# Layer 1's attention weights turned by DMA, its gate product moved to GpSimd

**Profiler page.** How to read it: one execution, slowest core, us unless ns; L and a number is a source line. 1 busy time by engine, 2 the same in 40 slices (tenths; PEclk the granted TensorE clock), 3 DMA queues, 4 the chain that set the end, 5 groups by cost and what they waited for, 6 DMA issues and landing times.

```text
span 4082.9 us, 92372 instructions; the slowest of 8 cores (4064.6 to 4082.9 us)
## 1 busy us (share of the span) xinstructions
PE 3006.2 (74%) x25626; PEld 1876.7 (46%) x25960; DVE 2549.8 (62%) x5055; ACT 2420.4 (59%) x4563; POOL 2058.3 (50%) x2658
## 2 busy tenths in 40 slices
PE   4777777768777777766777777776787777777766
PEld 2444455454444444443345544554444444444432
DVE  4444444434789898895544444444358888888893
ACT  3555555563677777773355555556446766666770
POOL 5444444421566676664444444443136666666660
PEclk8988888889999999988899889888888988888979
DMA  5211111114311111105611212222351222220105
GB/s 134 53 32 33 32 30 32 33 20 151 88 32 32 32 32 32 32 17 153 166 35 33 40 35 38 40 40 38 99 144 23 40 40 40 37 34 20 33 6 166
DMA packets 268613, 219.34 MB, mean 54 GB/s; under 512 B 78224, under 2 KB 242704, under 8 KB 268128
## 3 DMA queue, kind: packets, MB, share of 16 engines
q1 hardware_dynamic: 164640, 154.71, 13.0%
q0 software_dynamic: 103488, 58.72, 11.3%
HBM read 171.05 MB, written 101.06 MB: 67 GB/s over the span
## 4 chain that ended last, share of the span: by engine, by line
PE 32%; issue 20%; DVE 18%; POOL 9%; DMA 8%; ACT 8%; DVEq 1%; SPq 1%; POOLq 0%; ACTq 0%
DVE sb_work L1103 8%; PE ps L433 6%; PE ps L496 4%; PE ps L583 4%; PE ps L650 4%; DMA yp<-sb_work 3%; DMA x1p<-sb_work 3%; PE ps L637 3%; PE ps L502 3%; PE ps L550 3%; POOL sb_ss L1151 3%; ACT ps L855 2%; DVE sb_work L1071 2%; PE ps L673 2%; DMA sb_work<-xp 2%
## 5 line engine op out<-in xcount | busy, mean ns | idle before, releaser
L1324 POOL TENSOR_TENSOR sb_work<-sb_work 128x1024 bf16<-128x1024 f32 (+5 forms) x680 | 1105.2, 1632 | 537.5 <-DVE sb_work L1103 510.1
L1103 DVE TENSOR_TENSOR_SCAN sb_work<-ps,sb_work,sb_cf 128x512 f32<-128x512 f32 (+1 forms) x832 | 1011.8, 1266 | 160.6 <-ACT ps L855 123.3
L827 ACT ACTIVATE sb_work<-ps,sb_cf 128x512 bf16<-128x512 f32 (+1 forms) x1024 | 664.4, 663 | 388.1 <-PE ps L550 380.9
L855 ACT ACTIVATE ps<-ps 128x1024 f32<-128x1024 f32 (+5 forms) x680 | 596.1, 877 | 465.3 <-PE ps L637 461.2
L433 PE MATMUL ps<-sb_wi,sb_hT 128*128 128x512 bf16 (+1 forms) x1910 | 648.3, 425 | 17.1 <-issue 6.6
L878 ACT ACTIVATE sb_work<-ps 128x1024 bf16<-128x1024 bf16 (+5 forms) x680 | 583.6, 858 | 34.6 <-PE ps L650 32.2
L583 PE MATMUL ps<-sb_Vb,sb_work 128*128 128x129 bf16 x4352 | 489.3, 236 | 53.5 <-ACT sb_work L827 22.9
L583 PEld LDWEIGHTS ps<-sb_Vb,sb_work 128*128 128x128 bf16 x4352 | 352.0, 106 | 380.8 <-issue 242.4
L550 PE MATMUL ps<-sb_q,sb_kT 128*128 128x128 bf16 x4352 | 473.4, 234 | 0.0
L650 PE MATMUL ps<-sb_c,sb_work 128*128 128x128 bf16 (+1 forms) x4624 | 391.2, 227 | 47.6 <-ACT sb_work L878 29.0
L1103 DVE TENSOR_TENSOR_SCAN sb_work<-ps,sb_cf 128x128 f32<-128x128 f32 (+4 forms) x528 | 393.5, 787 | 40.1 <-ACT ps L855 34.8
(11 more groups left out here) (103 smaller groups left out, 3868.1 us busy)
## 6 DMA issues: line engine op xcount, KB each, us to landing
sb_work<-xp SPq DMA_DIRECT2D x64, 512.0 KB, 4.4
sb_wi<-win POOLq DMA_DIRECT2D x32, 1024.0 KB, 10.5
k0p<-sb_stg SPq DMA_DIRECT2D x128, 128.0 KB, 1.9
v0p<-sb_stg SPq DMA_DIRECT2D x128, 128.0 KB, 1.9
x1p<-sb_work SPq DMA_DIRECT2D x32, 512.0 KB, 5.1
k1p<-sb_stg SPq DMA_DIRECT2D x128, 128.0 KB, 1.9
v1p<-sb_stg SPq DMA_DIRECT2D x128, 128.0 KB, 1.9
sb_work<-x1p SPq DMA_DIRECT2D x32, 512.0 KB, 4.4
```

Of the source, the lines that this page charges most:

```text
L827: ins = act.activation(out=o_, in_=i_, func=AF.Exp, bias=cf[:, F_BT + g * 16 + x["d"]:F_BT + g * 16 + x["d"] + 1])
L855: act.activation(out=z, in_=z, func=AF.Sigmoid, scale=-0.125).then_inc(sem["act_sg"], 1)
L1103: dve.tensor_tensor_scan(out=WW[:nq, h, cc:cc + wd][:, ::-1], data0=PS[:nq, (i % 2) * 2 + h, 0:wd][:, ::-1], data1=m_[:, ::-1], initial=1. ...
L1324: pool.tensor_tensor(out=a16[n % 3][:nq, :, 0:wd], in0=WW[:nq, :, cc + 1:cc + wd + 1], in1=WW[:nq, :, cc:cc + wd], op=ALU.subtract).then_i ...
```

**Old kernel.**

- median of 3 runs: 4079.71 us (4078.2 to 4144.54)
- profiled execution: 4084.93 us
- its span, slowest core: 4082.9 us (cores 4064.6 to 4082.9)
- busy, share of the span: PE 74%, PEld 46%, DVE 62%, ACT 59%, POOL 50%
- granted TensorE clock, mean: 0.902 to 0.905 over the cores
- SyncE's queue (hardware_dynamic): 154.71 MB

**Computes.**

```python
def stick_breaking_core(q, k, v, q_pos, k_pos):
    z = jnp.einsum('bqhd,bkhd->bhqk', q, k) * (DH_B ** -0.5)
    before = k_pos[None, :] < q_pos[:, None]
    log_beta = jax.nn.log_sigmoid(z)
    log_keep = jnp.where(before, log_beta - z, 0.0)
    log_keep_after = lax.cumsum(log_keep, axis=3, reverse=True) - log_keep
    a = jnp.where(before, jnp.exp(log_beta + log_keep_after), 0.0)
    return jnp.einsum('bhqk,bkhd->bqhd', a, v)

def stick_breaking_layer(x, norm_g, w_in, w_out, past_k=None, past_v=None):   # layer 1
    h = rms_norm(x, norm_g)
    q, k, v, gate = jnp.split(h @ w_in, [D_B, 2 * D_B, 3 * D_B], axis=-1)
    ...
    y = (o.reshape(b, s, D_B).astype(x.dtype) * jax.nn.silu(gate)) @ w_out
    return x + y, k, v
```

**Change tried.** TensorE's transposes of the weights and ScalarE's copies of them are gone. GpSimd writes the weights of a run in blocks of 128 keys with both heads side by side, and SyncE's queue turns the whole run with one transposing DMA from SBUF to SBUF; the stores of k and v, which that queue alone carried in this stage, stand between them. There are four buffers for the weights and four for the turned ones (three before), and the values of a run come four runs behind the scores instead of three. Of a finished query tile ScalarE copies the value outputs from PSUM to SBUF, and GpSimd multiplies them with the gate.

```diff
+NA = 4
...
-        a16 = [w16(4136 + 512 * i, 4648 + 512 * i).rearrange("p (h x) -> p h x", h=2) for i in range(3)]
-        aT = [w16(5672 + 512 * i, 6184 + 512 * i) for i in range(3)]
+        a16 = [w16(4136 + 512 * i, 4648 + 512 * i) for i in range(NA)]
+        aT = [w16(6184 + 512 * i, 6696 + 512 * i) for i in range(NA)]
+        ov = [work[:, 8232 + 128 * i:8360 + 128 * i] for i in range(2)]
...
-            def turn1(ph, n, rn):
-                x = rn[n % len(rn)]
-                nq, kw = x["nq"], min(128, x["wd"])
-                pe.wait_ge(sem["pool_df"], C("pool_df", (ph, n)))
-                if n:
-                    pe.wait_ge(sem["act_aT"], C("act_aT", (ph, n - 1)))
-                for kt in range((x["wd"] + 127) // 128):
-                    for h in range(2):
-                        ins = pe.transpose(bank16(BK_T1)[:kw, (kt * 2 + h) * nq:(kt * 2 + h + 1) * nq],
-                                           a16[n % 3][:nq, h, kt * 128:kt * 128 + kw], ident[:nq, :nq])
-                ins.then_inc(sem["pe_T"], 1)
-                C.up("pe_T", (ph, n))
...
-                pe.wait_ge(sem["act_aT"], C("act_aT", (ph, n)))
+                pe.wait_ge(sem["d_aT%d" % (n % NA)], C("d_aT%d" % (n % NA), (ph, n)))
                 if x["first"]:
                     if m >= 2:
-                        pe.wait_ge(sem["dve_oT"], C("dve_oT", (ph, m - 2)))
+                        pe.wait_ge(sem["act_o"], C("act_o", (ph, m - 2)))
...
-                for i in range(NR + 4):
+                for i in range(NR + 5):
                     if i + 1 < NR:
                         scores1(ph, si, i + 1, rn)
-                    if 0 <= i - 2 < NR:
-                        turn1(ph, i - 2, rn)
-                    if 0 <= i - 3 < NR:
-                        values1(ph, si, i - 3, rn)
+                    if 0 <= i - 4 < NR:
+                        values1(ph, si, i - 4, rn)
                     for g, u in end[i]:
...
-                    n = i - 2
-                    if 0 <= n < NR:
+                    n = i - 5
+                    if n >= 0 and rn[n % len(rn)]["last"]:
                         x = rn[n % len(rn)]
-                        nq, kw, nk = x["nq"], min(128, x["wd"]), (x["wd"] + 127) // 128
-                        act.wait_ge(sem["pe_T"], C("pe_T", (ph, n)))
-                        if n >= 3:
-                            act.wait_ge(sem["pe_av"], C("pe_av", (ph, n - 3)))
-                        act.activation(out=aT[n % 3][:kw, :nk * 2 * nq], in_=bank16(BK_T1)[:kw, :nk * 2 * nq],
-                                       func=AF.Copy).then_inc(sem["act_aT"], 1)
-                        C.up("act_aT", (ph, n))
+                        nq, m = x["nq"], n // len(rn) * tiles(si) + x["i"]
+                        act.wait_ge(sem["pe_av"], C("pe_av", (ph, n)))
+                        if m >= 2:
+                            act.wait_ge(sem["pool_o"], C("pool_o", (ph, m - 2)))
+                        for h in range(2):
+                            r0, r1 = h * 64, (h + 1) * 64
+                            ins = act.activation(out=ov[m % 2][r0:r1, 0:nq], in_=PS[r0:r1, BK_AV1 + m % 2, h * nq:(h + 1) * nq],
+                                                 func=AF.Copy)
+                        ins.then_inc(sem["act_o"], 1)
+                        C.up("act_o", (ph, m))
...
-                    n = i - 4
-                    if n >= 0 and rn[n % L]["last"] and n < NR:
-                        g, x = n // L, rn[n % L]
-                        w, nq, q0 = ph * NG + g, x["nq"], x["i"] * 128
-                        m = g * tiles(si) + x["i"]
-                        dve.wait_ge(sem["pe_av"], C("pe_av", (ph, n)))
-                        if x["i"] % 4 == 0:
-                            dve.wait_ge(sem["dve_pg"], C("dve_pg", (w, x["i"] // 4, 0)))
-                        for h in range(2):
-                            r0, r1 = h * 64, (h + 1) * 64
-                            ins = dve.tensor_tensor(out=oT[r0:r1, g, q0:q0 + nq], in0=PS[r0:r1, BK_AV1 + m % 2, h * nq:(h + 1) * nq],
-                                                    in1=gt_[w % 2][r0:r1, q0:q0 + nq], op=ALU.mult)
-                        ins.then_inc(sem["dve_oT"], 1)
-                        C.up("dve_oT", (ph, m))
...
-                        if n >= 3:
-                            pool.wait_ge(sem["pe_T"], C("pe_T", (ph, n - 3)))
-                        pool.tensor_tensor(out=a16[n % 3][:nq, :, 0:wd], in0=WW[:nq, :, cc + 1:cc + wd + 1], in1=WW[:nq, :, cc:cc + wd],
-                                           op=ALU.subtract).then_inc(sem["pool_df"], 1)
+                        if n >= NA:
+                            pool.wait_ge(sem["d_aT%d" % (n % NA)], C("d_aT%d" % (n % NA), (ph, n - NA)))
+                        kw, nk = min(128, wd), (wd + 127) // 128
+                        o_ = a16[n % NA][:nq, 0:nk * 256].rearrange("p (k h x) -> p h k x", h=2, x=128)[:, :, :, 0:kw]
+                        w1 = WW[:nq, :, cc + 1:cc + wd + 1].rearrange("p h (k x) -> p h k x", x=kw)
+                        w0 = WW[:nq, :, cc:cc + wd].rearrange("p h (k x) -> p h k x", x=kw)
+                        pool.tensor_tensor(out=o_, in0=w1, in1=w0, op=ALU.subtract).then_inc(sem["pool_df"], 1)
...
+                    e = n - 5
+                    if e >= 0 and e < NR and rn[e % L]["last"]:
+                        g, x = e // L, rn[e % L]
+                        w, nq, q0 = ph * NG + g, x["nq"], x["i"] * 128
+                        m = g * tiles(si) + x["i"]
+                        pool.wait_ge(sem["act_o"], C("act_o", (ph, m)))
+                        if x["i"] % 4 == 0:
+                            pool.wait_ge(sem["dve_pg"], C("dve_pg", (w, x["i"] // 4, 0)))
+                        pool.tensor_tensor(out=oT[:, g, q0:q0 + nq], in0=ov[m % 2][:, 0:nq], in1=gt_[w % 2][:, q0:q0 + nq],
+                                           op=ALU.mult).then_inc(sem["pool_o"], 1)
+                        C.up("pool_o", (ph, m))
...
+            def turn_weights(ph, si):
+
+                sp.wait_ge(sem["ph_dve"], 2 * ph + 1)
+                sp.wait_ge(sem["ph_act"], 2 * ph + 1)
+                sp.wait_ge(sem["ph_pool"], 2 * ph + 1)
+                rn = runs1(si)
+                due = defaultdict(list)
+                for a, b, g, u in pos1(si):
+                    if u[0] == "kv":
+                        due[b + 2].append((g, u))
+                for n in range(NG * len(rn) + 4):
+                    if n < NG * len(rn):
+                        x = rn[n % len(rn)]
+                        nq, nk, slot = x["nq"], (x["wd"] + 127) // 128, n % NA
+                        sp.wait_ge(sem["pool_df"], C("pool_df", (ph, n)))
+                        if n >= NA:
+                            sp.wait_ge(sem["pe_av"], C("pe_av", (ph, n - NA)))
+                        sp.dma_start_transpose(out=aT[slot][:, 0:nk * 2 * nq].rearrange("p (b q) -> p b q", q=nq),
+                                               in_=a16[slot][:nq, 0:nk * 256]).then_inc(sem["d_aT%d" % slot], 16)
+                        C.up("d_aT%d" % slot, (ph, n), 16)
+                    for g, u in due[n]:
+                        unit_out(ph, si, g, u)
...
-                for g in range(1, NG):
-                    if layer == 0:
+                if layer == 0:
+                    for g in range(1, NG):
                         for p in range(len(pairs_of(si))):
                             pair_out(ph, si, g, p)
-                    else:
-                        for u in units1(si):
-                            if u[0] == "kv":
-                                unit_out(ph, si, g, u)
+                else:
+                    turn_weights(ph, si)
```

More of the change, by code:

```diff
@@ L76, in __call__ @@
         return self.old[(sem, key)]
-SEMS = ["pe_y", "pe_hT", "pe_pr", "pe_t0", "pe_z", "pe_av", "pe_T",
-        "act_ss", "act_hT", "act_sq", "act_th", "act_v", "act_ck", "act_exp", "act_os", "act_sg", "act_aT",
+SEMS = ["pe_y", "pe_hT", "pe_pr", "pe_t0", "pe_z", "pe_av",
+        "act_ss", "act_hT", "act_sq", "act_th", "act_v", "act_ck", "act_exp", "act_os", "act_sg", "act_o",
         "act_pq", "act_kv", "act_gs", "act_pk", "act_set", "ph_act",
@@ L83 @@
         "dve_sc", "dve_pg", "dve_set", "ph_dve",
-        "pool_t", "pool_rsb", "pool_r4", "pool_rs", "pool_k", "pool_V", "pool_kb", "pool_df", "pool_one", "pool_set", "ph_pool",
+        "pool_t", "pool_rsb", "pool_r4", "pool_rs", "pool_k", "pool_V", "pool_kb", "pool_df", "pool_one", "pool_o", "pool_set", "ph_pool",
         "d_const", "d_g", "d_wo", "d_kc", "d_vc"]
 NST = 4
+NA = 4
 PHASES = [(0, 0), (0, 1), (1, 0), (1, 1)]
@@ L247, in build_program @@
         rsb = sb("rsb", [128, 4], F32)
-        work = sb("work", [128, 7680], F32)
+        work = sb("work", [128, 8488], F32)
         PS = es.enter_context(nc.psum_tensor("ps", [128, 8, 512], F32))
@@ L277, in build_program @@
         sem = {n: es.enter_context(nc.semaphore(n)) for n in SEMS}
```

(6 more changed lines are left out.)

**Forecast.** The prediction took VectorE to bound layer 1's attention (busy 91% and 83% of two stretches). It summed 4080 - 146 (gate product) - 40 (sigmoid waits) + 30 (added costs) = 3925 us and predicted 3930 us, range 3860 to 4660 us.

**Effect.** The edit cost 1.9% of the run time.

The changed kernel takes 4157.02 us (median of 4 runs, 4150.84 to 4159.75) against 4078.95 us; the ratio is 1.0192, with a 95% interval of 1.0172 to 1.0212. It became slower by 1.9%, where 3.7% less was forecast; the time lies inside the stated range, but on the other side of the kernel before. The profiled execution took 4159.75 us, its span is 4158.2 us. With any of these kernels the cores of one die, or of both, run some executions at a lower granted clock and some per cent longer; the ratios leave these executions out.

What follows compares the result with a forecast made beforehand.

Steps and rivals of the forecast that it cites:

- two of its terms: Layer 1's attention: 146 us off for VectorE's gate product and 40 us off for its waits on the sigmoid.
- a slow turning: Layer 1's attention: transposing transfers at a quarter or less of the plain rate set the pace; kernel ends at 4660 us.
- the gate product's 146 us: Layer 1's attention: VectorE's gate product, 0.276 us twice for each of 264 tiles, comes off the path almost in full.
- VectorE waits 40 us less for the sigmoid: Layer 1's attention: the sigmoid seldom queues behind a ScalarE copy now, so VectorE's idle time before scans falls 40 us.
- TensorE has slack: Layer 1's attention: VectorE is the bound, while ScalarE and TensorE have slack; removing TensorE's transposes was given no gain.
- A transfer lands in 4 us, is so hidden: Layer 1's attention: values are due some 7 us after the scans, subtraction takes 1.9 us, so a 4 us landing is hidden.
- the pace of one in 2.4 us: SyncE's queue in layer 1's attention: its 680 transfers of up to 256 KB must keep one per 2.4 us.
- the forecast's 0.9: SyncE's queue: 256 KB as a plain copy costs 0.9 us, at some 290 GB/s.
- The forecast's strongest way to the slow side: Layer 1's attention: at 4 us a full turning transfer the queue sets the pace, attention 2310 us; slower by over 2%: 0.40.
- this step of the forecast: Layer 1's attention: the transposing transfers' landing and pace, called the weak step because no row shows such a transfer.
- 30 us for later values, fuller drains and a lower TensorE clock: Whole-kernel sum: 30 us added as the change's cost for these three effects together.

**Why the prediction was wrong.**

It forecast 3930 us and the kernel took 4157.02 us against 4078.95 us before, a ratio of 1.0192 (1.0172 to 1.0212). **The main cause is TensorE's order around the one PSUM bank of the next group's projections:** a projection of the next group waits there until ScalarE or VectorE has emptied the bank (PSUM is the buffer that TensorE writes its results to), the next run's scores wait behind it, and so what the change took off VectorE, ScalarE and TensorE was turned into waiting. With a second bank for the projections and nothing else, all work done, the changed kernel takes 3994.86 us, 162 us less and 84 us below the kernel before (4078.95). The second cause is the transfers' late landing behind GpSimd's loads: with these loads cut to an eighth the changed kernel takes 4102.91 us, 54 us less, while the kernel before stays at 4076.24 us. With both out of the way it takes 3906.38 us, and the relief of VectorE comes through: the two attentions of layer 1 take 1593 us instead of the 1773 of the kernel before, with VectorE busy for 149 us less and idle for 31 us less. That this lies close to the forecast is partly luck, as the forecast had neither the second bank nor the smaller loads, and two of its terms came out wrong. The measured 4157.02 us lie inside the stated range, which reached up to 4660 us, but this bears out nothing either: the range reached so far for a slow turning that did not happen.

The two causes weigh differently in what was measured. Of the 78 us by which the change made the kernel slower, late landing is 54 (shown by the cut loads, with the control); the other 24 are not parted. What the second bank explains is the missing gain. How much of its 162 us was already lost in the kernel before is open.

Point by point:

- *VectorE bounds layer 1, so the gate product's 146 us come off nearly in full.* This step failed. VectorE was busy for 91% of a stretch of the first phase, but by the gain from the second bank another loop ran beside it that was nearly as long: the scores, the sigmoid, the emptying of a projection by ScalarE, the next projection, the next scores (in the kernel before this loop is read from the waits and was not tested). In the two attentions of layer 1 VectorE's busy time fell by 131 us (1552 to 1421) and its idle time rose by 205 us (221 to 426). The product's move alone, made in the kernel before, cost 28 us (4107.49 us): there VectorE's waits for ScalarE and GpSimd in the first phase grew from 69.0 to 162.2 us, since both got 264 tiles more and ScalarE does them in its order between two sigmoids. On top of the DMA turning the move saved 18 us, not 146 (4174.99 us with the product back on VectorE).
- *ScalarE's copies go, and VectorE waits 40 us less for the sigmoid.* This failed too. ScalarE was busy for 387 us less in the whole kernel (2420.4 to 2033.1), yet VectorE's wait for the sigmoid grew from 47.6 to 149.3 us in the first phase's attention and from 110.5 to 191.0 in the second's. ScalarE was not late by its own work: its sigmoid waited for TensorE's scores, 465.3 us before and 940.0 us after.
- *TensorE has slack.* It had idle time, but not all of it was slack: 115.3 us of the first phase's attention were waits for the projections' bank. With the transposes gone those waits grew to 196.0 us; perhaps the transposes had filled part of the same gaps, which no run shows. With the second bank they all but vanish (5.4 us are left), and TensorE's scores wait for VectorE's scans instead, 193.7 us.
- *A transfer lands in 4 us, is so hidden, and keeps the pace of one in 2.4 us.* Right in the median: 2.8 us, of which the queue is held for 1.22 us. By the Trainium skill (Advanced Engine Details and Errata, X-Bar Transpose (TRN2)) turning DMAs are as fast as ordinary ones. The trace agrees in the time to landing, with 2.8 us for at most 256 KB between 2.1 us for plain stores of 128 KB and 4.8 us for plain loads of 512 KB. It does not agree in the time of the DMA engines: SyncE's queue took 779 us more of them for 143.8 MB more, 185 GB/s against 291 GB/s before, and here the measurement decides. So 256 KB cost 1.4 us of that time and not the forecast's 0.9, still below 2.4. The forecast's strongest way to the slow side, turning at a quarter of the plain rate or less, did not happen.
- *What this step of the forecast left out was the company.* In the first phase the transfers of the fourth to sixth run of a group, beside the weight load (1 MB on GpSimd's queue), took 8.4 to 9.4 us on average, and up to 13.8; with that load cut to an eighth they took 3.1 to 5.2. Four buffers don't cover that, and TensorE, GpSimd and VectorE stood in turn (VectorE for 4.14 us in one place). The kernel before made the same loads and no step of its attention hung on a DMA within a run. The Trainium skill (DMA: Bandwidth & Descriptors, Rules for kernel authors) states that DMAs of all issuing engines share the same 16 DMA engines and interleave; the trace agrees, as SyncE's transfers are slowed by a load from another queue.
- *The forecast added 30 us for later values, fuller drains and a lower TensorE clock.* The granted clock fell from 0.99 to 0.86 between 1100 and 1700 us. But with TensorE's transposes made beside the DMA turning, result unread and loads cut, the clock came back from 0.87 to 0.97 and the time did not fall (4122.89 us against 4102.91 without them). The clock is no main cause; what it costs by itself, without the work that keeps it up, stays open.

The pieces don't add up one by one, as they share waits: late landing costs 54 us with one bank and 88 us with two. What the DMA turning alone costs without late landing was not measured (with it, 96 us). Nor was a second bank tried in the kernel before, which has something in each of its eight banks in layer 1: the bank's gain is a gain that the DMA turning makes possible and that the change did not take up.

**What to carry to other kernels.**

A busy share of 91% does not say that an engine sets the pace. Look at what ends the idle time of the engines that feed it; if they wait in order for a single buffer, then work taken off the busy engine can come back as waiting, and a freed buffer (here a PSUM bank, 162 us) can be worth more than the freed time: try it in the same change. When a step within a short loop is moved to DMA, size its buffers by the landing beside the largest load on any queue, not by the median (more buffers were not tried here); and an in-order engine that takes over small work does it in front of its critical operation.

**What the runs showed of the hardware.**

- A transposing DMA of up to 128 x 1024 bf16 from SBUF to SBUF held SyncE's queue for 1.22 us and landed 2.8 us after its issue; a plain store of 128 KB held it for about 0.5 us. In the first phase's fourth run of a group, with 1 MB loading from GpSimd's queue, the landing was 9.4 us on average, and issues were drawn out too (that of a seventh run took 3.21 us).
- The queue's packets rose from 164640 to 744096 for 143.8 MB more (154.71 to 298.52), so the turned bytes went in packets of about 250 bytes (143.81 MB over 579456 packets).
- The 143.8 MB of turned bytes took 779 us more of the 16 DMA engines' time on SyncE's queue (13.0% of 4082.9 us before, 31.5% of 4158.2 after), about 185 GB/s, where the queue's plain transfers in the kernel before had moved 291 GB/s.
- With GpSimd's loads cut to an eighth, after a wait of 2.82 us in a phase that ran at full clock, TensorE's granted clock was 0.50 for 1417 to 1422 us: eight products took 1.86 us instead of 1.04.
